# Hybrid decoder step on one core: a norm's factor moved behind the matmuls, raw rows ahead of it, at the first and second norm, and half-size blocks in the DeltaNet inverse

## The chip, the cores and the metric

One Trainium2 chip, one core. The metric is the device time of one execution in microseconds (us); the time before is the median of three runs. All times of engines below come from one profiled execution. The engines are TensorE (PE; its weight loads are PEld), VectorE (DVE), ScalarE (ACT), GpSimd (POOL) and SyncE (SP, which here mostly starts transfers); "ACTq", "DVEq" and the like are an engine's own sequencer.

## What is computed

The reference runs one decoder layer over 1024 new tokens of a prompt and 8 x 4 sampled tokens, 1056 tokens in all, with 1024 features:

```python
xn = rmsnorm(x, g_norm_mix)                 # x * rsqrt(mean(x*x) + EPS) * g
proj = xn @ w_in                            # conv b/c/h, q/k/v, z, a, b, two gates
...
a_mat = m + jnp.eye(C, dtype=m.dtype)       # per chunk of 64 tokens and head, unit lower triangular
sol = lax.linalg.triangular_solve(a_mat, rhs, left_side=True, lower=True, unit_diagonal=True)
...
h = x + (gate_a * y_a + gate_b * y_b) @ w_o
h = h + peer(rmsnorm(h, g_norm_ffn), w_query, sub_keys, expert_u, expert_v)
```

`a_raw` and `b_raw` are columns of `proj`, from which the decay and beta of a Gated DeltaNet with 4 heads of 128 features are made; q, k and v go through a short causal convolution first. `peer` multiplies the second norm's output by `w_query`, scores it against keys, and picks experts.

## The kernel before

Everything stands with features on the 128 partitions: 1024 features are KD = 8 chunks `k`, and a row of a chunk holds the 1056 tokens, so that a chunk of the residual `HID` is 128 x 1056. Products are in full float32 by three products of a high and a low part: `XH`/`XL` for the rows, `WH`/`WL` for the weights, XH x WH + XL x WH + XH x WL. A **unit** is one block of 128 output columns: 8 chunks x 3 products x 3 thirds of 352 tokens = 72 matmuls into three PSUM banks, with two sets of banks in turn (`products`, its matmul is L369 in the profile). The weights of a unit are split by ScalarE (`split_hi`, L351) and VectorE (`split_lo`, L356) while another unit runs. The program of each engine is written out by hand in order; engines meet by semaphores.

The RMS norm ahead of the projection (N_MIX) and of the query product (N_FFN) goes like this. ScalarE squares each chunk (`rms_square`, L398), VectorE adds (`rms_add`, L408), TensorE sums over partitions with a matrix of ones (`rms_pe`, L425), ScalarE makes the factor `rn` by Ln and Exp (`rms_act`, L413, L415). Then per chunk VectorE writes `xt = HID * gain * rn` (L1680), ScalarE rounds it to `XH` (`norm_act`, L433) and VectorE subtracts for `XL` (L1674). `keep_busy` (L420) are TensorE matmuls whose sums nobody reads, around the sums. `pair_products` (L387) then runs the first two units chunk by chunk together as chunks become ready. Behind the first norm this pair is the one of a and b ("AB") and the first q unit; ScalarE empties AB's banks (`ab_evac`, L826 to L829) and q's (L847 to L850). The third unit reuses AB's banks and waits for `free_q`. Ahead of the second norm stand the 8 W_o units, whose sums VectorE adds to the residual (L1976); behind it the query units, emptied by ScalarE into `qst` and `qrow` (L1071, L1072).

The DeltaNet stage works on four pairs of 128-token tiles (`u` = 0, 1, four heads each) and a last tile of the samples. Each 128 x 128 block holds two chunks of 64 tokens, and the inverse of its triangular matrix is made by doubling: at each of six levels x = BT x TM (`dn_level_x`), t = X x TTR (`dn_level_t`), both by `mm4` (L1300), an update TTR - t on VectorE (L1799), a new mask BT (L1795), and r, a transpose (`turn`, L1308) of TTR that ScalarE copies to TM (L938). X goes back through ScalarE (L934). In between stand matmuls of the gate projection, `g_fill` (L1326), so many parts as a table gives for each step; a part is 8 matmuls, and three parts a third of a gate unit that ScalarE copies out (`gst`, L889):

```python
G_PAIR = [("c0", 2), ("c1", 1), ("p0", 2), ("p1", 2)]
G_PAIR += [("r00", 2), ("r01", 0)]
for l in range(1, LEVELS):
    G_PAIR += [(f"x{l}0", 1), (f"x{l}1", 0), (f"t{l}0", 0), (f"t{l}1", 0 if l < LEVELS - 1 else 1)]
    if l < LEVELS - 1:
        G_PAIR += [(f"r{l}0", 1), (f"r{l}1", 0)]
```

Here "c" stands ahead of a pair's preparation, "p" ahead of `dn_pairs` (first products of a tile), "r0", "x", "t", "r" ahead of the steps of those names. The rows of tokens that `dn_pairs` needs come back through DRAM by a DMA of POOL's queue (`DN<-token_rows`).

## Time and profile before

| | us |
|---|---|
| median of 3 runs | 3402.99 (3402.82 to 3405.4) |
| profiled execution, its time | 3412.07 |
| its span | 3410.2 |
| TensorE busy | 3289.5 (96%) |
| VectorE busy | 2551.9 (75%) |
| ScalarE busy | 1045.2 (31%) |
| GpSimd busy | 982.2 (29%) |

### The profile page before, as it was taken

The page shows a single profiled execution, that of the slowest core. Times are in us where ns is not written, and L with a number is a line of the kernel's source. Part 1 is how long each engine was busy: PE and PEld are TensorE (multiplying, and loading weights), DVE is VectorE, ACT ScalarE, POOL GpSimd, SP SyncE. Part 2 cuts the span into 40 slices and gives each one's busy share as a digit, 9 for nine tenths or more (in the row PEclk, how much of TensorE's full clock was granted, in tenths as well). Part 3 has the DMA queues.
Part 4 walks back from the last instruction along what each step waited for, and adds up shares of the span by engine and source line. Part 5 has one row for each costly group of instructions (what it writes and reads, how often), then busy time and mean ns, then how long its engine had stood idle before and what let it go on. Part 6 is the DMA issues. An engine that isn't in the chain of part 4 may idle for free.

```text
span 3410.2 us, 56095 instructions
## 1 busy us (share of the span) xinstructions
PE 3289.5 (96%) x21094; PEld 3227.4 (95%) x21094; DVE 2551.9 (75%) x4907; ACT 1045.2 (31%) x1392; POOL 982.2 (29%) x794
## 2 busy tenths in 40 slices
PE   7999999999999999998998999999999999999996
PEld 6989999999999999998997999999999999999996
DVE  5554342334441799999997999999999999999996
ACT  5753332312322322324452222222222222222222
POOL 0000000000000211110004555555555555555550
PEclk9999999999999999999998999999999999999998
DMA  3111112212322333337899999999999999998992
GB/s 111 38 59 51 53 55 72 71 43 94 122 66 94 110 109 108 105 108 223 265 270 342 342 320 322 327 341 325 319 328 339 326 317 330 338 328 316 329 326 103
DMA packets 305789, 702.78 MB, mean 206 GB/s; under 512 B 24240, under 2 KB 124604, under 8 KB 304640
## 3 DMA queue, kind: packets, MB, share of 16 engines
q0 software_dynamic: 100032, 367.33, 29.7%
q1 hardware_dynamic: 104112, 276.89, 24.2%
q10 hardware_dynamic: 101520, 56.89, 5.5%
q8 instruction: 79, 1.29, 0.2%
q14 instruction: 46, 0.38, 0.0%
HBM read 608.76 MB, written 92.25 MB: 206 GB/s over the span
## 4 chain that ended last, share of the span: by engine, by line
PE 77%; DVE 16%; DMA 2%; DVEq 2%; ACT 1%; issue 1%; ACTq 0%; SPq 0%; POOL 0%; POOLq 0%; PEldq 0%
PE PS L1630 30%; PE PS L369 16%; PE PS L1613 14%; PE PS L1326 5%; PE PS L1300 4%; DVE HOTG L2153 3%; PE PS L1544 3%; DVE HOT L2149 1%; PE PS L387 1%; DVE HOT L2150 1%; DVE fold L2081 1%; DVE besti L2025 1%; DVE sc L2016 1%; DVE besti L2017 1%; DVEq L2079 1%
## 5 line engine op out<-in xcount | busy, mean ns | idle before, releaser
L1630 PE MATMUL PS<-AH,VH 128*128 128x368 f32 x2048 | 514.4, 332 | 16.8 <-DVE VL L2176 11.3
L1630 PE MATMUL PS<-AH,VL 128*128 128x368 f32 x2048 | 515.3, 332 | 0.0
L790 POOL DMA_INDIRECT SLOT<-rows_u,EID x256 | 343.6, 1342 | 594.5 <-DVE XLF L2192 265.8
L1630 PE MATMUL PS<-AL,VH 128*128 128x368 f32 x2048 | 510.3, 330 | 0.0
L790 POOL DMA_INDIRECT SLOT<-rows_v,EID x256 | 330.8, 1292 | 210.4 <-DVE SLOT L2183 172.1
L1630 PEld LDWEIGHTS PS<-AH,VH 128*128 128x128 f32 x2048 | 365.7, 189 | 18.8 <-DVE VL L2176 12.5
L1630 PEld LDWEIGHTS PS<-AL,VH 128*128 128x128 f32 x2048 | 366.8, 189 | 0.0
L1630 PEld LDWEIGHTS PS<-AH,VL 128*128 128x128 f32 x2048 | 366.2, 189 | 0.0
L1165 ACT ACTIVATE VH<-VRAW 128x512 fp32r<-128x512 f32 x256 | 157.9, 628 | 566.5 <-PE PS L1630 565.7
L2192 DVE SCALAR_TENSOR_TENSOR XLF<-SLOT,GA,XLF 128x1024 f32<-128x1024 f32 x256 | 327.9, 1281 | 0.5 <-DMA SLOT<-rows_v,EID 0.3
L2183 DVE SCALAR_TENSOR_TENSOR SLOT<-SLOT,XHF 128x1024 f32<-128x1024 f32 x256 | 312.2, 1221 | 8.9 <-DMA SLOT<-rows_u,EID 8.9
L2265 DVE TENSOR_TENSOR HID<-HID,PS 128x736 f32<-128x736 f32 x256 | 235.8, 921 | 99.6 <-PE PS L1630 98.7
L1544 PE MATMUL PS<-XH,WH 128*128 128x368 f32 x1024 | 265.9, 338 | 16.5 <-DVE WL L1990 16.5
L1544 PE MATMUL PS<-XL,WH 128*128 128x368 f32 x1024 | 262.7, 335 | 0.0
L1544 PE MATMUL PS<-XH,WL 128*128 128x368 f32 x1024 | 262.4, 335 | 0.0
L1613 PE MATMUL PS<-XH,WH 128*128 128x368 f32 x1024 | 256.1, 331 | 3.6 <-DVE WL L2164 3.6
L1613 PE MATMUL PS<-XH,WL 128*128 128x368 f32 x1024 | 257.2, 332 | 0.0
L1613 PE MATMUL PS<-XL,WH 128*128 128x368 f32 x1024 | 254.2, 329 | 0.0
L369 PE MATMUL PS<-XH,WH 128*128 128x352 f32 x984 | 216.9, 328 | 2.4 <-ACTq L829 1.3
L369 PE MATMUL PS<-XH,WL 128*128 128x352 f32 x984 | 212.5, 323 | 0.0
L369 PE MATMUL PS<-XL,WH 128*128 128x352 f32 x984 | 212.3, 324 | 0.0
L1544 PEld LDWEIGHTS PS<-XH,WH 128*128 128x128 f32 x1024 | 182.4, 190 | 21.8 <-DVE WL L1990 20.4
(346 smaller groups left out, 6330.3 us busy)
## 6 DMA issues: line engine op xcount, KB each, us to landing
RAW<-experts_u SPq DMA_DIRECT2D x128, 512.0 KB, 6.3
VRAW<-experts_v SPq DMA_DIRECT2D x256, 256.0 KB, 5.8
gate_matrices<-stg ACTq DMA_DIRECT2D x21, 2048.0 KB, 10.3
GW<-gate_matrices SPq DMA_DIRECT2D x96, 384.0 KB, 7.1
RAW<-weights SPq DMA_DIRECT2D x69, 512.0 KB, 3.6
activations<-AS SPq DMA_DIRECT2D x64, 368.0 KB, 2.5
AS<-activations SPq DMA_DIRECT2D x64, 368.0 KB, 3.0
GW<-gate_matrices SPq DMA_DIRECT2D x32, 320.0 KB, 6.0
```

Source lines behind the costliest of these rows:

```text
L369: mm = pe.matmul(PS[:, 3 * s + t, 0:TH], w[:, slot, k * P:k * P + P], x[:, k - base, t * TH:t * TH + TH], start=(k == chunks[0] and n == 0 ...
L790: pool.indirect_dma_start(out=SLOT[n % NSLOT][:, :], out_offset=None, in_=table, in_offset=bass.IndirectOffsetOnAxis(ap=ids, axis=0)).then ...
L1165: act.activation(VH[:, d % 2, :], VRAW[:, d % 4, :], ACT.Copy).then_inc(v_hi, 1)
L1300: ins = pe.matmul(out(h), lhs(h), rhs(h), start=start, stop=stop)
L1326: mm = pe.matmul(PS[:, 7, 0:TH], w[:, slot, k * P:k * P + P], x[:, k, t * TH:t * TH + TH], start=n == 0, stop=n == 3 * KD - 1)
L1544: mm = pe.matmul(e_bank(slot, t), w[:, slot, k * P:k * P + P], x[:, k, T0 + t * CH:T0 + t * CH + CH], start=(k == 0 and p == 0), stop=(k = ...
L1613: mm = pe.matmul(PS[:, 2 * c + t, 0:CH], w[:, c, k * P:k * P + P], x[:, k, T0 + t * CH:T0 + t * CH + CH], start=(k == 0 and p == 0), stop= ...
L1630: mm = pe.matmul(PS[:, 4 + 2 * (d % 2) + t, 0:CH], w[:, d % 2, c * P:c * P + P], x[:, c, t * CH:t * CH + CH], start=(c == 0 and n == 0), s ...
L2153: ins = dve.tensor_tensor(HOTG[:, s % 2, k], HOT2[:, s % 2], row(2 + k), ALU.mult)
L2183: dve.scalar_tensor_tensor(out=rows, in0=rows, scalar=1.0, in1=x, op0=ALU.mult, op1=ALU.mult, accum_out=SD[:, j:j + 1]).then_inc(sp_use, 1)
L2192: dve.scalar_tensor_tensor(out=total, in0=rows, scalar=GA[:, j:j + 1], in1=total, op0=ALU.mult, op1=ALU.add).then_inc(sp_use, 1)
L2265: dve.tensor_tensor(row, row, dset(2 + d % 2), ALU.add).then_inc(acc_done, 1)
```

## The change

Three things are changed.

First norm: the pair of AB and the first q unit takes rows times gain without the factor ("raw"), ScalarE writes the high part (`raw_high`) and VectorE the low part (`raw_low`). The sums over partitions are two matmuls of 512 tokens and one of 32 (`rms_pe_wide`, `rms_pe_rest`) in two other banks, amid the pair. The factor is multiplied in where the banks are emptied, on VectorE (`first_ab`, `first_q`). Behind the raw rows the scaled rows are made for all later units: even chunks by GpSimd (`scaled_even`), odd ones by VectorE (`scaled_odd`) into a buffer `xq` of two rows, split by `scaled_high` and `scaled_low`. `x_used` counts chunks that the pair no longer needs. There are 3 filler matmuls instead of 15.

Second norm: the same, with raw rows of chunks 0 to 6 prepared while the last W_o unit runs; the pair of query units follows that unit without fillers, and VectorE empties it times the factor (`query_rows`).

DeltaNet: TTR, TM and X are treated as two 64 x 64 blocks on the diagonal (LO, HI) for levels 1 to 5, and the 64 x 64 corner at level 6; r is a product with the identity. ScalarE evicts the LO block of X and both of TM, VectorE the HI block of X. The table of fill parts is changed.

```diff
+        def pair_products(pe, first, base, lead, ahead):
             both = KD - 3
-            order = [(k, s) for k in range(both) for s in (first, 1 - first)]
+            order = [(k, s) for s in (first, 1 - first) for k in range(lead)]
+            order += [(k, s) for k in range(lead, both) for s in (first, 1 - first)]
             order += [(k, s) for s in (first, 1 - first) for k in range(both, KD)]
             for k, s in order:
                 if s == first:
                     pe.wait_ge(xl_done, base + k + 1)
+                if (k, s != first) in ahead:
+                    ahead[k, s != first]()
                 for n in range(3):
                     for t in range(3):
                         w, x = ((WH, XH), (WH, XL), (WL, XH))[n]
@@ -388,6 +396,8 @@
                                        x[:, k, t * TH:t * TH + TH], start=(k == 0 and n == 0), stop=(k == KD - 1 and n == 2))
                 if k == KD - 1:
                     mm.then_inc(unit_done, 1)
+                elif s != first:
+                    mm.then_inc(x_used, 1)
...
+        def raw_high(act, k, col):
+            act.activation(XH[:, k, :], HID[:, k, :], ACT.Copy, scale=gain(col, k)).then_inc(xh_done, 1)
+        def raw_low(dve, k, col, base):
+            dve.wait_ge(xh_done, base + k + 1)
+            dve.scalar_tensor_tensor(out=XL[:, k, :], in0=HID[:, k, :], scalar=gain(col, k), in1=XH[:, k, :].bitcast(F32),
+                                     op0=ALU.mult, op1=ALU.subtract).then_inc(xl_done, 1)
...
+        def scaled_even(pool, r, base):
+            pool.wait_ge(rms_rn, r + 1)
+            for k in range(0, KD, 2):
+                if k >= 2:
+                    pool.wait_ge(xl_done, base + KD + k - 1)
+                pool.tensor_tensor(xq[:, 0, :], HID[:, k, :], rn[:, :], ALU.mult).then_inc(xp_done, 1)
...
+        def scaled_high(act, r, k, col, used, unit):
+            if k % 2:
+                act.wait_ge(xt_done, KD // 2 * r + k // 2 + 1)
+            else:
+                act.wait_ge(xp_done, KD // 2 * r + k // 2 + 1)
+            if k < KD - 1:
+                act.wait_ge(x_used, used + k + 1)
+            else:
+                act.wait_ge(unit_done, unit)
+            act.activation(XH[:, k, :], xq[:, k % 2, :], ACT.Copy, scale=gain(col, k)).then_inc(xh_done, 1)
+        def scaled_low(dve, k, col, base):
+            dve.wait_ge(xh_done, base + KD + k + 1)
+            dve.scalar_tensor_tensor(out=XL[:, k, :], in0=xq[:, k % 2, :], scalar=gain(col, k),
+                                     in1=XH[:, k, :].bitcast(F32), op0=ALU.mult, op1=ALU.subtract).then_inc(xl_done, 1)
...
-        G_PAIR = [("c0", 2), ("c1", 1), ("p0", 2), ("p1", 2)]
-        G_PAIR += [("r00", 2), ("r01", 0)]
+        G_PAIR = [("c0", 3), ("c1", 0), ("p0", 0), ("p1", 3)]
+        G_PAIR += [("r00", 3), ("r01", 0)]
...
-        G_FIRST = [("q0", 3), ("q1", 3), ("c0", 2)]
+        G_FIRST = [("q0", 3), ("q1", 3), ("c0", 0)]
...
-            G_FIRST + G_PAIR[1:] if i == 0 else G_PAIR if i < NPAIR else G_LAST)]
+            G_FIRST + G_PAIR[1:5] + [("r01", 3)] + G_PAIR[6:] if i == 0 else G_PAIR if i < NPAIR else G_LAST)]
...
-            keep_busy(pe, 6, 7)
-            rms_pe(pe, N_MIX, rn)
-            keep_busy(pe, 9, 7)
-            pe.wait_ge(rms_rn, N_MIX + 1)
+            keep_busy(pe, 3, 7)
+            rms_pe_wide(pe, N_MIX)
             pe.drain().then_inc(l2_mm, 2)
-            pe.wait_ge(lo_done, 2)
-            pair_products(pe, 0, 0)
-            def qkv_unit(i, r, between=None):
+            pe.wait_ge(lo_done, 1)
+            pair_products(pe, 0, 0, 1, {(0, True): lambda: pe.wait_ge(lo_done, 2),
+                                        (1, False): lambda: rms_pe_rest(pe, N_MIX)})
...
+            def block4(out_lo, out_hi, lhs, rhs):
+                for h in range(H):
+                    ins = pe.matmul(bank(out_lo)[LO, h, LO], lhs[LO, h, LO], rhs(h)[LO, LO], start=True, stop=True)
+                    if out_hi is not None:
+                        ins = pe.matmul(bank(out_hi)[HI, h, HI], lhs[HI, h, HI], rhs(h)[HI, HI], start=True, stop=True)
+                return ins
+            def dn_block_r(u, ready, both):
+                pe.wait_ge(dn_t, ready)
+                block4(3 * u + 1, 3 * u + 2 if both else None, dnh(u, TTR), lambda h: const("ident")).then_inc(dn_tr, 1)
+            def dn_block_x(u, n, nb):
+                pe.wait_ge(dn_b, nb)
+                pe.wait_ge(dn_tm, n)
+                block4(3 * u, 3 * u + 2, dnh(u, BT), lambda h: dnh(u, TM)[:, h, :]).then_inc(dn_x, 1)
+            def dn_block_t(u, n, nv):
+                pe.wait_ge(dn_xs, n)
+                pe.wait_ge(dn_xv, nv)
+                block4(3 * u + 2, 3 * u, dnh(u, X), lambda h: dnh(u, TTR)[:, h, :]).then_inc(dn_tt, 1)
...
-            keep_busy(pe, 5, 7)
-            pe.wait_ge(free_h, KD + 2)
-            rms_pe(pe, N_FFN, rn)
-            keep_busy(pe, 9, 7)
-            pe.wait_ge(rms_rn, N_FFN + 1)
-            pe.wait_ge(lo_done, B_WQ + 2)
-            pe.wait_ge(free_w, 2)
-            pair_products(pe, 1, KD)
-            with pe.Fori(1, HP // 2) as i:
+                    o_unit(i, r)
+            o_unit(KD // 2 - 1, 0)
+            o_unit(KD // 2 - 1, 1, x_used)
+            def second_query():
+                pe.wait_ge(lo_done, B_WQ + 2)
+                pe.wait_ge(free_h, KD + 2)
+            pe.wait_ge(lo_done, B_WQ + 1)
+            pe.wait_ge(free_h, KD + 1)
+            pair_products(pe, 1, 2 * KD, 3, {(0, True): second_query,
+                                             (1, True): lambda: rms_pe_wide(pe, N_FFN),
+                                             (3, False): lambda: rms_pe_rest(pe, N_FFN)})
...
+            def scaled(r, col, base, at_k, between):
+                for k in range(0, KD, 2):
+                    scaled_odd(dve, r, k + 1)
+                    scaled_low(dve, k, col, base)
+                    if k == at_k:
+                        between()
+                    scaled_low(dve, k + 1, col, base)
...
+            def first_ab():
+                split_lo(dve, 3, 0)
+                dve.wait_ge(unit_done, filled(B_AB))
+                dve.wait_ge(free_q, 2)
+                dve.tensor_tensor(thirds(abx[:, :]), pset(0, 32 + H), thirds(rn[0:32 + H, :]), ALU.mult).then_inc(free_q, 1)
+            scaled(N_MIX, S_MIX, 0, 6, first_ab)
...
+            def dn_block_update(u, n):
+                dve.wait_ge(dn_tt, n)
+                for half, at_bank in ((LO, 3 * u + 2), (HI, 3 * u)):
+                    part = dnh(u, TTR)[half, :, half]
+                    ins = dve.tensor_tensor(part, part, bank(at_bank)[half, :, half], ALU.subtract)
+                ins.then_inc(dn_t, 1)
...
+            def query_rows(j):
+                dve.wait_ge(unit_done, filled(unit_of(B_WQ + j)))
+                dve.wait_ge(free_w, 2 + j)
+                dve.tensor_tensor(qst[:, j, :], PS[:, 3 * (1 - j), 0:P], rn[:, 0:P], ALU.mult)
+                dve.tensor_tensor(thirds(qrow[:, j, :]), pset(1 - j), thirds(rn[:, :]), ALU.mult).then_inc(free_w, 1)
+            def first_query():
+                split_lo(dve, B_WQ + 3, B_WQ % 2)
+                query_rows(0)
+            scaled(N_FFN, S_FFN, 2 * KD, 2, first_query)
```

VectorE's order at the first norm (WL is a weight split; XL, xq, xt rows as above; in_w: gains loaded), before:

```order
L356 TENSOR_TENSOR WL<-RAW,WH 128x1024 [waits hi_done] x2
L1680 SCALAR_TENSOR_TENSOR xt<-HID,SW,rn 128x1056 [waits rms_rn,in_w]
L1680 SCALAR_TENSOR_TENSOR xt<-HID,SW,rn 128x1056
L1674 TENSOR_TENSOR XL<-xt,XH 128x1056 [waits xh_done]
L1680 SCALAR_TENSOR_TENSOR xt<-HID,SW,rn 128x1056
L1674 TENSOR_TENSOR XL<-xt,XH 128x1056 [waits xh_done]
```

and with the change (the rows left out go on like the two above them):

```order
L461 SCALAR_TENSOR_TENSOR XL<-HID,SW,XH 128x1056 [waits xh_done,in_w]
L358 TENSOR_TENSOR WL<-RAW,WH 128x1024 [waits hi_done] x2
L461 SCALAR_TENSOR_TENSOR XL<-HID,SW,XH 128x1056 [waits xh_done] x7
L487 TENSOR_TENSOR xq<-HID,rn 128x1056 [waits rms_rn]
L503 SCALAR_TENSOR_TENSOR XL<-xq,SW,XH 128x1056 [waits xh_done] x2
...
L503 SCALAR_TENSOR_TENSOR XL<-xq,SW,XH 128x1056 [waits xh_done]
L358 TENSOR_TENSOR WL<-RAW,WH 128x1024 [waits hi_done]
L1857 TENSOR_TENSOR abx<-PS,rn 36x1056 [waits free_q,unit_done]
L503 SCALAR_TENSOR_TENSOR XL<-xq,SW,XH 128x1056 [waits xh_done]
L1865 TENSOR_TENSOR pad<-PS,rn 128x704 [waits unit_done,newq_set]
```

The multiplications by the factor and the split of the next unit's weights now stand behind the low parts of scaled rows. GpSimd's transfer of `hist` (L736) stands behind its four products, where it was first.

TensorE's order in one level of the inverse (L1326 is gate fill; DN_79 to DN_80 are the heads' blocks of tiles), before:

```order
L1326 MATMUL PS<-XH,WL 128x352
L1300 MATMUL PS<-DN_79 128x128 [waits dn_tm,dn_b]
L1300 MATMUL PS<-DN_79 128x128 x3
...
L1300 MATMUL PS<-DN_79 128x128 [waits dn_xs]
L1300 MATMUL PS<-DN_79 128x128 x3
L1300 MATMUL PS<-DN_80,DN_79 128x128 [waits dn_xs]
L1300 MATMUL PS<-DN_80,DN_79 128x128 x3
L1326 MATMUL PS<-XH,WH 128x352 [waits g_evac,lo_done]
...
L1308 MATMUL PS<-C,DN_79 128x128 [waits dn_t]
L1308 MATMUL PS<-C,DN_79 128x128 x3
```

and with the change (one row is one matmul, here too; L1447 is gate fill):

```order
L1447 MATMUL PS<-XL,WH 128x352
L1469 MATMUL PS<-DN_81 64x64 [waits dn_tm,dn_b]
L1471 MATMUL PS<-DN_81 64x64
...
L1469 MATMUL PS<-DN_81 64x64 [waits dn_xv,dn_xs]
L1471 MATMUL PS<-DN_81 64x64
...
L1469 MATMUL PS<-DN_82,DN_81 64x64 [waits dn_xv,dn_xs]
L1471 MATMUL PS<-DN_82,DN_81 64x64
...
L1447 MATMUL PS<-XH,WL 128x352
...
L1469 MATMUL PS<-C,DN_81 64x64 [waits dn_t]
L1471 MATMUL PS<-C,DN_81 64x64
```

Every step has twice the matmuls on a quarter of the array each; the fill stands where it stood.

TensorE's order at the second norm (L369 is the last W_o unit), before:

```order
L369 MATMUL PS<-XH,WL 128x352 x3
...
L420 MATMUL PS<-C 128x352 x5
L425 MATMUL PS<-rn,C 128x352 [waits rms_sum,free_h]
L425 MATMUL PS<-rn,C 128x352 x2
L420 MATMUL PS<-C 128x352 x9
L387 MATMUL PS<-XH,WH 128x352 [waits free_w,xl_done,lo_done,rms_rn]
```

and with the change (L395 is the pair):

```order
L371 MATMUL PS<-XH,WL 128x352 x3
L395 MATMUL PS<-XH,WH 128x352 [waits xl_done,free_h,lo_done]
...
L395 MATMUL PS<-XH,WH 128x352 [waits xl_done]
...
L395 MATMUL PS<-XH,WH 128x352 [waits free_h,lo_done]
...
L467 MATMUL PS<-rn,C 128x512 [waits rms_sum]
L467 MATMUL PS<-rn,C 128x512
...
L472 MATMUL PS<-rn,C 128x32 [waits rms_ln,xl_done]
```

The fillers are gone, and the sums stand behind the pair's first chunks.

## Rows read from the trace of the kernel before

**Rows 1.** The page's first line, and its chain by engine (shares of the span).
```profile
span 3410.2 us, 56095 instructions
...
PE 77%; DVE 16%; DMA 2%; DVEq 2%; ACT 1%; issue 1%; ACTq 0%; SPq 0%; POOL 0%; POOLq 0%; PEldq 0%
```

**Rows 2.** Chain, first norm and projection: start us, us, what.
```profile
16.77 5.71 PE PS L420 x12
...
24.30 1.05 ACT rn L413
...
31.72 19.07 PE PS L387 x117
...
51.07 5.29 ACTq L829
...
56.50 11.88 PE PS L369 x72
...
82.43 11.64 PE PS L369 x72
```

**Rows 3.** The same chain, second norm.
```profile
1000.57 1.27 DVE HID L1976
...
1014.05 23.41 PE PS L387 x144
1037.46 69.94 PE PS L369 x432
```

**Rows 4.** The same chain, start of the DeltaNet stage.
```profile
217.46 7.88 DMA DN<-token_rows
...
242.33 3.63 PE PS L1300 x32
245.96 1.29 PE PS L1326 x8
247.25 0.87 PE PS L1308 x8
```

**Rows 5.** Timeline, first norm: start us, us, engine, line, operation; in brackets idle before.
```profile
25.37 1.28 ACT L415 ACT_TABLE_LOAD   x1
26.66 1.08 ACT L415 ACTIVATE rn<-rn 128x1056 f32<-128x1056 f32 x1
...
32.91 1.25 DVE L1674 TENSOR_TENSOR XL<-xt,XH 128x1056 fp32r<-128x1056 f32 x1
33.03 1.09 ACT L433 ACTIVATE XH<-xt 128x1056 fp32r<-128x1056 f32 x1 [1.51 <-DVE xt L1680]
...
34.26 1.32 DVE L1680 SCALAR_TENSOR_TENSOR xt<-HID,SW,rn 128x1056 f32<-128x1056 f32 x1
```

**Rows 6.** GpSimd's products: ns min/median/max, first and last start us, form.
```profile
L758 POOL TENSOR_TENSOR WL<-RAW,WH x29: 2354/2395/3068, 1110.3 to 1515.2; 128x1024 fp32r<-128x1024 f32 x29
```

**Rows 7.** Windows: us, then PE, PEld, DVE, ACT, POOL busy; granted clock.
```profile
224.65:242.33 17.68, 14.73 (x98) 14.43 (x99) 10.02 (x21) 9.41 (x25) 0.00 (x0) 0.90 0.07 24
231.80:235.70 3.90, 3.89 (x17) 3.90 (x18) 0.00 (x0) 1.06 (x1) 0.00 (x0) 0.56 0.12 46
```

**Rows 8.** Timeline of TensorE in the expert stage: 64-row tiles amid full ones.
```profile
1188.20 0.50 PE L1544 MATMUL PS<-XH,WL 128*128 128x368 f32 x2
1188.62 2.06 PE L1514 MATMUL PS<-KEYS,qst 64*128 64x128 f32 x32
1190.61 0.60 PE L1544 MATMUL PS<-XH,WH 128*128 128x368 f32 x2
1191.04 0.50 PE L1544 MATMUL PS<-XL,WH 128*128 128x368 f32 x2
```

**Rows 9.** Groups by form, 384.0 to 463.3: busy us, mean ns of one, idle before.
```profile
L1799 DVE TENSOR_TENSOR DN<-DN,PS 128x512 f32<-128x512 f32 x12 | 8.2, 685 | 24.0 <-PE PS L1300 24.0
...
L934 ACT ACTIVATE DN<-PS 128x512 f32<-128x512 f32 x12 | 7.2, 597 | 7.6 <-PE PS L1300 7.6
```

**Rows 10.** Waits, same stretch: waiter, releaser: us in all, times, longest.
```profile
PE PS L1326 <- ACT gst L889: 2.0, 2, 1.3
```

**Rows 11.** Timeline in the last W_o unit.
```profile
992.83 1.22 DVE L356 TENSOR_TENSOR WL<-RAW,WH 128x1024 fp32r<-128x1024 f32 x1
```

More of the change, by code:

```diff
@@ L357, in split_lo, with products @@
                               ALU.subtract).then_inc(lo_done, 1)
-        def products(pe, slot, s, xh, xl, chunks=range(KD), base=0, ready=None, between=None):
+        def products(pe, slot, s, xh, xl, chunks=range(KD), base=0, ready=None, between=None, used=None):
             steps = [(k, n, t) for k in chunks for n in range(3) for t in range(3)]
@@ L426, in rms_pe, with gain @@
             mm.then_inc(rms_mm, 1)
-        xt_done, xh_done, xl_done = sem("xt_done"), sem("xh_done"), sem("xl_done")
-        def norm_act(act, base):
-            for k in range(KD):
-                act.wait_ge(xt_done, base + k + 1)
-                act.activation(XH[:, k, :], xt[:, k % 2, :], ACT.Copy).then_inc(xh_done, 1)
+        xt_done, xp_done, xh_done, xl_done, x_used = (sem(n) for n in ("xt_done", "xp_done", "xh_done", "xl_done", "x_used"))
+        def gain(col, k):
+            return SW[:, col + k:col + k + 1]
@@ new lines, in raw_high, with rms_pe_wide @@
+        def raw_high(act, k, col):
[4 more added lines that the diff above has]
+                                     op0=ALU.mult, op1=ALU.subtract).then_inc(xl_done, 1)
+        def rms_pe_wide(pe, r):
+            pe.wait_ge(rms_sum, (KD + 2) * (r + 1))
+            for b in range(2):
+                mm = pe.matmul(PS[:, 6 + b, :], const("ones"), rn[:, 512 * b:512 * b + 512], start=True, stop=True)
+            mm.then_inc(rms_mm, 1)
@@ L840, in qkv_act @@
                 s = 1 - r
-                if not last:
+                if not last and not first:
                     split_hi(act, r, 16 * i + 32, 2 * i + (r + 2))
@@ L1059, in _, with o_act @@
-            split_hi(act, (B_WQ + 1) % 2, 16 * ((B_WQ + 1) // 2 + 1), filled(unit_of(B_WQ - 1)))
-            rms_act(act, N_FFN)
-            act.drain().then_inc(free_w, 2)
-            norm_act(act, KD)
+            def o_act(i, r, before=None):
+                nxt = B_O + r + 1
+                split_hi(act, nxt % 2, 16 * i + 16 * (nxt // 2 + 1), 2 * i + filled(unit_of(B_O) + r - 1))
+                if before is not None:
+                    before()
+                act.wait_ge(free_h, 2 * i + (r + 3))
+                rms_square(act, HID[:, ds(2 * i + r, 1), :].rearrange("p n t -> p (n t)"), 2 * i + r, r,
+                           N_FFN, sqb)
@@ new lines, in o_last @@
+            def o_last():
+                for k in range(KD - 1):
+                    act.wait_ge(x_used, KD - 1 + k + 1)
+                    raw_high(act, k, S_FFN)
+                split_hi(act, (B_WQ + 1) % 2, 16 * ((B_WQ + 1) // 2 + 1), filled(unit_of(B_WQ - 1)))
+            with act.Fori(0, KD // 2 - 1) as i:
+                for r in range(2):
+                    o_act(i, r)
+            o_act(KD // 2 - 1, 0)
+            o_act(KD // 2 - 1, 1, o_last)
+            raw_high(act, KD - 1, S_FFN)
@@ L1505, in _ @@
                     pe.wait_ge(free_w, 2 * i + (r + 1))
-                    products(pe, 1 - r, 1 - r, XH, XL).then_inc(unit_done, 1)
+                    products(pe, 1 - r, 1 - r, XH, XL, ready=(xl_done, 3 * KD) if i == 1 and r == 0 else None
+                             ).then_inc(unit_done, 1)
             def sel_scores(n):
@@ L1978, in _, with o_raw @@
+            def o_raw():
+                for k in range(KD - 1):
+                    raw_low(dve, k, S_FFN, 2 * KD)
+            with dve.Fori(0, KD // 2 - 1) as i:
+                for r in range(2):
+                    o_sum(i, r)
                     rms_add(dve, 2 * i + r, r, N_FFN, sqb, rn)
-            dve.drain()
+            o_sum(KD // 2 - 1, 0)
+            rms_add(dve, KD - 2, 0, N_FFN, sqb, rn)
+            o_sum(KD // 2 - 1, 1, o_raw)
             split_lo(dve, B_WQ + 2, (B_WQ + 1) % 2)
-            norm(HID, N_FFN, S_FFN, KD)
@@ L1983, in _ @@
+            def first_query():
+                split_lo(dve, B_WQ + 3, B_WQ % 2)
+                query_rows(0)
+            scaled(N_FFN, S_FFN, 2 * KD, 2, first_query)
+            query_rows(1)
+            for j in range(2, HP - 1):
                 split_lo(dve, B_WQ + j + 2, (B_WQ + j + 1) % 2)
```

270 lines of the change are left out of this document (179 added, 91 removed).

## The prediction, written before the changed kernel was run

> **What bounds the kernel now.** I read the page's first line and its chain first: the span is 3410.2 us, and 77% of the chain that ended last is TensorE [rows 1]. Time is therefore won where TensorE waits or computes less, in three places. Around the first norm, the chain [rows 2] goes from twelve filler matmuls at 16.77 over the factor (24.30) to the first pair of units, which starts at 31.72 only, because every row needs the factor first; a unit behind it takes 11.64, or 11.64/8 = 1.455 per chunk, and the unit at 56.50 waits for ScalarE's three gate evictions (5.29). Around the second norm [rows 3] it is the same: the last W_o sum at 1000.57, the pair at 1014.05. In the DeltaNet stage each doubling level is on the chain with 1.29 of gate fill, 3.63 of x and t products, 1.29 of fill and 0.87 of r [rows 4]: 7.08 a level, TensorE without a break, so fewer or cheaper passes there count in full.
>
> **First norm: +4.2.** Durations are those of [rows 5]: Copy 1.09, table load 1.28, Exp 1.08, the scaling on VectorE 1.32 (1.24 from start to start where it runs back to back), the subtraction 1.25. None shows Copy with a factor or the scaling that subtracts; I take them at these prices (at nothing less, since the elements are the same; at most one more pass of 1.3, which would move both sides of the first pair alike). TensorE: fewer fillers end near 20.3, the wide sums near 22.1, and the first chunk of AB starts there, of q behind it; the rest sum lies behind Ln at 25.05. After that 14 of 16 chunk-units at 1.455 follow and are paced by TensorE, since raw rows come every 1.32: the pair ends at 25.3 + 14 x 1.455 = 45.65, where it ended at 31.72 + 16 x 1.455 = 55.0 [rows 2]. The factor is there at 28.2 (27.8 before). So 9.35 are gained there.
>
> They are lost behind it. GpSimd may write the scaled rows only after the last raw low part (near 35.6 on VectorE). Two chunks then go round one buffer: GpSimd product, ScalarE high part, VectorE low part, and only then the next product. GpSimd's product of 1024 columns takes 2.395 [rows 6], so 2.47 for 1056; with 0.15 to wake, 1.09, 1.31 and two hops of 0.05 a round is 5.1. Low parts of chunks 0, 2, 4, 6 end at 40.7, 45.8, 50.9, 56.0. The weight split for the next unit stands on VectorE behind that of chunk 6 (57.25), and the multiplication that empties AB's banks behind the split (58.5); the unit waits for both. It starts at 58.7 instead of 56.50: +2.2. TensorE is then idle for 13 us. In the stretch from 224.65 TensorE waited 2.95 in all, and for 3.9 behind the last of these waits the granted clock was 0.56, so most of it was at 1.2 and not at 2.4 GHz [rows 7]; half of four microseconds lost is **+2.0** (bounds: 0.2, as in the unit of 11.88 that followed a short wait [rows 2], and 3 if the climb is longer). Softplus on ScalarE, behind 58.5, ends near 70, under the end of the unit at 72.3. Behind it TensorE is busy throughout, so +4.2 stays.
>
> **DeltaNet: -18.1.** Per pair of tiles, pairs 2 to 4:
> - x and t: 24 steps of 8 passes at 3.63/32 = 0.113, 21.8. New: 20 block steps of 16 passes on 64x64 and 4 corner steps of 8. A pass with half the columns is taken at half, 0.057, and two blocks in different halves of rows and columns at the same time, 0.028: 0.454 a step, 10.9. No row shows a 64x64 pass. The nearest is a stretch where 32 passes of 64-row tiles, halves in turn, took 2.06 [rows 8], 0.064 each against 0.113: two ran at once. Bounds: 0.454, and 0.907 if they run one by one. I take the low end: **-10.9**.
> - r: 12 steps of 0.435 (0.87/2, a pass each) become matmuls of two passes, 10 block steps and 2 half ones at 0.454: **+0.2**.
> - Between full-array fill and blocks the array changes its tiling 13 times there and back (r0, six of x and t, five of r, one fill inside the last t). From 1188.20 to 1191.04 [rows 8] are 2.84: four full matmuls of 0.167 (0.67), 32 passes two at a time (16 x 0.113 = 1.80), leaves 0.37, say 0.4 there and back: **+5.2**. Bounds: 0.1 (hidden, below) and 0.5.
> - Waits. Before, x of the second tile (0.907) hid the eviction of the first, 0.597 [rows 9] with hops of 0.25. Now 0.454 must hide the eviction of half the columns, some 0.36 by the step from 1.09 for 1056 to 0.597 for 512, and the hops: 0.2 each in six levels, and 0.35 more in the two where ScalarE first copies a gate third: **+1.9**. The two updates of 64 rows (0.685 for a whole one, [rows 9]) lie behind the fill of 1.29. The stall of 0.5 for a weight split at level 3 goes: **-0.5**.
> - Start: the fill is now three parts, none, none, three, so a gate third ends with a group and TensorE no longer waits for its copy behind ScalarE's decays, 2.0 in two waits [rows 10]: **-2.0**.
>
> Sum -6.1 a pair, 6.3 a level instead of 7.08. Tiling against the trace: the 0.4 stands on one place in the rows, where a mode is entered and left once. The Trainium skill, "TensorEngine Tiling (Array Packing)", section "Tiling Modes", says that a change of the tiling mode drains TensorE, while tiles of one mode work independently; the first speaks against this change, the second for it. The trace agrees with both, with its 0.37 and its 2.06; with the second alone the sum for this stage would be some -39, with the first alone +31.
>
> The first pair is apart. No copy was waited for there, so its levels give -4.1. Five parts of fill (6.45) that ran while the tokens' rows came by DMA (217.46 for 7.88, [rows 4]) now stand behind them. From 224.65 to 242.33 TensorE was idle 2.95, and slow for 3.9 [rows 7]; some 4.1 of this is now covered by the parts, and the longer idle stretch ahead costs one more climb of the clock, 2.0. So +4.3, and +0.2 for the pair. 3 x -6.1 + 0.2 = **-18.1** (bounds -39 and +31, above).
>
> **Second norm: -8.4.** Raw rows of chunks 0 to 6 are prepared while the last W_o unit runs. The weight split ends at 994.05 [rows 11], then seven low parts at 1.24 end at 1002.8, so the last W_o sum (1.27) is at 1002.75 instead of 1000.57, squares and sums behind it. TensorE meanwhile runs three chunks of the second unit of the pair, 1000.35 to 1004.7, waits 0.55, then the other; wide and rest sums lie inside; the pair ends at 1026.2 instead of 1037.4. The factor is there at 1014.5. The scaled rounds of 5.1 give low parts 0, 2, 4, 6 at 1019.6, 1024.7, 1031.4 (the weight split and the first query's two multiplications, 2.8, stand behind chunk 2 on VectorE), 1036.4. Unit 3 of this stage starts at 1027.5, halts per chunk, and ends at 1039.4 instead of 1048.95; the next waits for the second query's multiplications and its split (1040.5) and ends at 1052.25, where [rows 3] put it at 1037.46 + 2 x 11.64 = 1060.7: **-8.4**. From there on TensorE is without a break both times. Bounds: -12 (no wait from the scaled rounds) and -4 (rounds of 6, a clock that falls in the halts).
>
> **Sum:** 4.2 - 18.1 - 8.4 = -22.3. The profiled execution took 3412.07 for a span of 3410.2, so one with the change 3389.8; it lies 9.1 above the median of the runs, 3402.99, which gives 3380.7, **3381**.
>
> **Rivals.**
> 1. The blocks run one by one. Then a block step is 0.907: x and t +9.0, r +4.5, waits -1.2 per pair, so +6.2 for pairs 2 to 4 and +12.5 for the first, B +31 instead of -18: +27, **3430**, slower. It decides from the price of one step: 0.1 on a step is 30 x 0.1 x 4 = 12, so at 0.64 nothing is left of the gain. For it: no diagonal pair of blocks is in the trace. Against: the 2.06 of [rows 8]. 13%.
> 2. Between these, blocks that overlap in part (0.6 to 0.68), or that the evictions hold up (three on ScalarE and two on VectorE where one was): within 0.2%, **3400**. 12%.
> 3. The change of tiling is hidden, since the wait for an eviction lies at the same place: 0.1 instead of 0.4, 13 x 0.3 x 4 = 15.6 more, **3365**. For it: in [rows 8] nothing was waited for. Against: a step there begins behind fill that had no wait. 13%.
> 4. GpSimd is held back by VectorE. Its products took 2.354 to 3.068 [rows 6]; at 3.1 four of them cost 2.6 in each norm, +5.2, **3386**. For it: VectorE works in the whole stretch. Against: the median. It is a part of the forecast's case, one in four of it. The Trainium skill, "GPSIMD Engine Reference", section "1. Specifications", says that GpSimd shares its SBUF ports with VectorE when this has two SBUF inputs, as here; the longest of [rows 6] would agree.
> 5. The clock falls in the DeltaNet stage, as it did at 231.8: at 0.56 for a tenth of some 310 us it costs 14 and more, **3395 to 3420**. For it: 0.56 after an idle stretch [rows 7]. Against: no wait of that length arises inside the levels. 7%.
>
> **Numbers.** The forecast has 55% with -10 to -33 (3370 to 3393), rivals 13, 12, 13 and 7 as above. A measurement here can tell about 0.2%, 6.8 us. Faster by more: 55 + 13 and 2 of rival 2 and 5, 70%; within: 12%; slower: 13 and 5, 18%. The range from 3360 to 3412 leaves out most of rival 1, and the outer edges of 3 and 5: two in ten.
>
> **What will show it.** First pair of units: start near 22, end near 46, next unit near 58.7 at a low clock. Levels: 16 passes of a block step in 0.45, fill to fill 6.3; if 0.9, rival 1. A gap of some 0.2 ahead and behind of each block group; if none, rival 3. GpSimd's products 2.47 or 3.1. Second norm: pair from 1000 less what came before, unit 3 with halts, and 8.4 between the ends of unit 4. The prediction would be wrong above all by the price of a 64x64 pass, which no row of before has.

## The result, and the profile after

The changed kernel takes 3394.47 us (median of 9 runs, 3392.45 to 3396.98); the kernel before took 3405.37 beside it (9 runs, 3402.51 to 3411.35). The ratio is 0.9965 with an interval of 0.9956 to 0.9973: 0.35% faster. The forecast was 22.3 us less; measured are 10.9 between the medians. The profiled execution of the changed kernel lies at its median, 3394.47; its page begins:

```profile
span 3392.7 us, 58455 instructions
```

The chain at the first norm, beside [rows 2] (start us, us, what):

```profile
22.55 3.12 PE PS L395 x18
...
35.85 2.48 POOL xq L480
...
40.97 3.48 POOL xq L480
...
47.08 3.42 POOL xq L480
...
59.03 1.23 DVE WL L358
...
61.50 13.34 PE PS L371 x72
...
88.88 11.64 PE PS L371 x72
```

The pair starts 9.2 earlier than before, and the third unit 5.0 later (61.50 for 56.50); the unit that [rows 2] had at 82.43 stands at 88.88. GpSimd's first product takes 2.48, as forecast, and each of the three behind it about a microsecond more. The timeline of both engines shows why (start us, us, engine, line, operation; in brackets the idle time before):

```profile
35.85 2.46 POOL L480 TENSOR_TENSOR xq<-HID,rn 128x1056 f32<-128x1056 f32 x1 [35.28 <-DVE XL L461]
35.87 3.56 DVE L487 TENSOR_TENSOR xq<-HID,rn 128x1056 f32<-128x1056 f32 x1
...
39.57 2.55 DVE L503 SCALAR_TENSOR_TENSOR XL<-xq,SW,XH 128x1056 fp32r<-128x1056 f32 x2
...
40.97 3.47 POOL L480 TENSOR_TENSOR xq<-HID,rn 128x1056 f32<-128x1056 f32 x1 [2.65 <-DVE XL L503]
...
42.21 3.34 DVE L487 TENSOR_TENSOR xq<-HID,rn 128x1056 f32<-128x1056 f32 x1
```

At 35.85 GpSimd is first and takes 2.46; VectorE's product of the same size, 0.02 behind it, takes 3.56 where it takes 1.26 alone (below), and ends 1.1 after GpSimd's. At 40.97 VectorE is amid its two low parts (to 42.12); GpSimd's product takes 3.47 and ends at 44.44, 2.3 behind them. So each ends behind the other's instruction by nearly what it takes alone (1.1 of 1.26, and 2.3 of 2.46), as if it waited until that whole instruction is over. The Trainium skill, "SBUF — State Buffer", section "SBUF: two separate sides", says this: the ports that VectorE (with two inputs in SBUF) and GpSimd share are locked for a whole instruction, and the loser blocks. The trace agrees, with 3.56 and 3.47.

Behind the idle stretch the third unit has half the clock for 3.5 us (columns as in [rows 7]):

```profile
61.50:65.00 3.50, 3.50 (x13) 3.50 (x14) 2.94 (x5) 3.48 (x4) 0.47 (x3) 0.54 0.39 139
```

In the DeltaNet stage blocks run two at a time, each pair of passes 0.058 from the next (a step of 16 passes in 0.467). The lines are the way from gate fill into blocks and back:

```profile
404.49 0.32 PE L1447 MATMUL PS<-XH,WH 128*128 128x352 f32 x1
404.74 0.27 PE L1469 MATMUL PS<-C,DN 64*64 64x64 f32 x1
404.74 0.27 PE L1471 MATMUL PS<-C,DN 64*64 64x64 f32 x1
404.85 0.22 PE L1469 MATMUL PS<-C,DN 64*64 64x64 f32 x1
404.85 0.22 PE L1471 MATMUL PS<-C,DN 64*64 64x64 f32 x1
404.90 0.22 PE L1469 MATMUL PS<-C,DN 64*64 64x64 f32 x1
...
405.67 0.22 PE L1471 MATMUL PS<-C,DN 64*64 64x64 f32 x1
405.82 0.43 PE L1447 MATMUL PS<-XL,WH 128*128 128x352 f32 x1
406.08 0.32 PE L1447 MATMUL PS<-XH,WL 128*128 128x352 f32 x1
```

The first pass starts 0.25 behind the start of the last fill matmul, the second pair of passes 0.11 behind the first, and the fill 0.15 behind the last pass. In the kernel before, where the whole array runs on both sides, a product starts 0.16 behind the last fill matmul and the fill 0.03 behind the last product. So there and back costs 0.26: 0.09, 0.05 and 0.12. (The first fill matmul takes 0.25 to the next one in both kernels.) One pair of tiles, from its last fill of 24 matmuls to the next one's, took 79.3 before and takes 73.9 (columns as in [rows 7]). In the kernel before:

```profile
379.30:458.60 79.30, 76.85 (x586) 75.70 (x586) 33.12 (x59) 29.66 (x60) 2.15 (x4) 1.00 0.17 55
```

In the changed kernel:

```profile
380.70:454.60 73.90, 71.98 (x876) 67.12 (x874) 37.93 (x77) 28.56 (x70) 2.13 (x4) 1.00 0.18 59
```

TensorE is busy 4.9 less, idle 1.9 for 2.45, at full clock. At the second norm, beside [rows 3] (chain):

```profile
987.98 5.92 PE PS L395 x36
...
1001.45 3.54 POOL xq L480
...
1007.63 3.48 POOL xq L480
...
1030.78 58.54 PE PS L371 x360
```

From the end of the last W_o unit (987.98) to the end of the query units (1089.32) it is 101.3; before it was 1107.40 - 1000.42 = 107.0. So 5.6 are gained there.

The two profiled executions are 17.5 apart, the medians 10.9. A second profile of the kernel before (first experiment) has a span of 3403.9, in the middle of its runs. Against it the changes, stage by stage from the pieces of the chain, are:

| stretch | ends in the second profile of before | ends in the changed kernel | difference in length | forecast |
|---|---|---|---|---|
| to the first gate fill | 207.09 | 213.13 | +6.0 | +4.2 |
| four pairs of tiles | 538.12 | 528.65 | -15.5 | -18.1 |
| sample tile, to the next unit | 619.97 | 611.98 | +1.5 | 0 |
| other units and W_o | 994.49 | 987.98 | +1.5 | 0 |
| second norm and query units | 1101.47 | 1089.32 | -5.6 | -8.4 |
| experts, to the end | 3403.9 | 3392.7 | +0.9 | 0 |

The first line varies between executions: over all profiles of this study, the first gate fill starts between 206.7 and 210.7 with the first norm as before (five profiles) and between 213.1 and 214.4 with the changed one (four, without the run of fillers and the runs with rows on VectorE).

### The profile page after: what moved, and what is told of

Same layout as the page of the kernel before. It is cut to its first block, busy times and chain, and to the rows that moved or that the text cites. A ratio compares the mean times of both kernels' runs of the same rounds, so it can differ in the third digit from the quotient of the medians.

```text
span 3392.7 us, 58455 instructions
## 1 busy us (share of the span) xinstructions
PE 3256.2 (96%) x22194; PEld 3184.3 (94%) x22194; DVE 2597.8 (77%) x4995; ACT 1055.9 (31%) x1443; POOL 1008.8 (30%) x802
## 4 chain that ended last, share of the span: by engine, by line
PE 75%; DVE 17%; DMA 3%; DVEq 2%; issue 2%; ACT 1%; POOL 1%; ACTq 0%; SPq 0%; POOLq 0%; PEldq 0%
PE PS L1795 30%; PE PS L371 16%; PE PS L1778 14%; PE PS L1447 5%; DVE HOTG L2388 3%; PE PS L1709 3%; PE PS L1421 2%; DVE HOT L2384 1%; DVE HOT L2385 1%; PE PS L1469 1%; DVE fold L2316 1%; DVE besti L2260 1%; DVE sc L2251 1%; DVE besti L2252 1%; DVEq L2314 1%
## 6 DMA issues: line engine op xcount, KB each, us to landing
GW<-gate_matrices SPq DMA_DIRECT2D x96, 384.0 KB, 7.2
```

## The experiments

**The kernel before, again**, with nothing edited.

> This is the kernel before, unchanged, profiled a second time. The first profile of it took 3412.07, the median of its nine runs is 3405.37, and the two profiles differ by 17.5 in span while the medians differ by 10.9. Theory (the profiled execution of before was a slow one somewhere): the second profile is near 3405 and lies within 1 us of the first up to the end of the query units at 1107, the rest of the difference lying in the expert stage or at a place where the clock climbs (231.8, 553). Rival (the expert stage gives back what the stages before gain): the second profile has the same stages, 2303 us from 1107 to the end, and the time is 3410 or more.

Measured: 3405.89, ratio 0.9999 (0.9989 to 1.0008). The second profile agrees with the first to within 0.5 up to the end of the four pairs (538.19 and 538.12) and in the expert stage, and differs by 4.2 in the sample tile and 1.7 behind it. The window from 555 to 560 of the first profile (the granted clock is the figure behind the five engines' busy times):

```profile
555.00:560.00 5.00, 4.45 (x20) 3.54 (x20) 1.41 (x2) 0.46 (x1) 0.00 (x0) 0.50 0.21 36
```

and the same window of the second:

```profile
555.00:560.00 5.00, 4.45 (x31) 3.94 (x31) 1.41 (x2) 0.46 (x1) 0.00 (x0) 1.00 0.41 111
```

So behind the same wait of TensorE for a transfer the clock fell in one execution and not in the other. The profiled execution from which my rows were read had lost some 6 us there, at one of the two places that the theory named.

**The DeltaNet part alone**: the kernel before with blocks and new table, both norms as before.

```diff
-                    dn_level_r(u, P, 2 * LEVELS * i + (u + 1))
+                    dn_block_r(u, 2 * LEVELS * i + (u + 1), True)
```

> The DeltaNet part alone (blocks and the new fill table), both norms as before. By the two traces the four pairs give +0.5, -5.5, -5.5, -5.5 and the last tile -2.7, so theory: -16 to -19 against before, 3386 to 3389, ratio 0.995. Rival (part of what is gained is given back in the expert stage, whatever stage gained it): -10, ratio 0.997.

Measured: 3392.0, ratio 0.9948 (0.9934 to 0.9961), -17.7 by the ratio (the medians are 15.1 apart). The theory held, and the rival's 0.997 lies outside the interval. Pairs 2 to 4 take 73.8 here too.

**Both norms, without the DeltaNet part**: the changed kernel with full blocks and the old table.

```diff
-                    dn_block_r(u, 2 * LEVELS * i + (u + 1), True)
+                    dn_level_r(u, P, 2 * LEVELS * i + (u + 1))
```

> Both norms changed, the DeltaNet part as before. By the two traces the first norm loses 6.45 and the second gains 5.6, so theory: +1, 3404 to 3408, ratio 1.000, no change to be told. Rival (the norms as I forecast them, +4.2 and -8.4): -4, ratio 0.9988.

Measured: 3408.14, ratio 1.0001 (0.9992 to 1.0010). The theory held: the two norms together bring nothing, as what the second gains the first loses. The rival's 0.9988 lies outside the interval.

**Scaled rows on VectorE alone**, in both norms:

```diff
-                pool.tensor_tensor(xq[:, 0, :], HID[:, k, :], rn[:, :], ALU.mult).then_inc(xp_done, 1)
+            dve.tensor_tensor(xq[:, 0, :], HID[:, k, :], rn[:, :], ALU.mult).then_inc(xp_done, 1)
...
                 for k in range(0, KD, 2):
+                    scaled_even(dve, r, k)
                     scaled_odd(dve, r, k + 1)
```

> The changed kernel, with the even scaled rows made by VectorE and not by GpSimd in both norms; everything else stands. Theory (a product on GpSimd and one on VectorE hold each other up: rounds of 6.1 where 5.1 was forecast, and VectorE alone needs 1.25 + 1.25 + 1.31 + 1.31 = 5.1 a round): the third unit starts near 57.6 instead of 61.5, the fourth query unit near 1027.5 instead of 1030.8 less what came before, 6 to 7 us less in all, ratio to before 0.9945. Rival (GpSimd is slow by itself, or VectorE becomes the bound): rounds of 6 or more, no change to the changed kernel, ratio 0.9965.

Measured: 3388.61, ratio 0.9943 (0.9929 to 0.9957), some 7 less than the changed kernel, as the theory said; the rival's 0.9965 lies outside the interval. VectorE's timeline:

```profile
36.98 1.26 DVE L479 TENSOR_TENSOR xq<-HID,rn 128x1056 f32<-128x1056 f32 x1
38.34 1.26 DVE L486 TENSOR_TENSOR xq<-HID,rn 128x1056 f32<-128x1056 f32 x1
39.52 2.65 DVE L502 SCALAR_TENSOR_TENSOR XL<-xq,SW,XH 128x1056 fp32r<-128x1056 f32 x2
42.26 1.26 DVE L479 TENSOR_TENSOR xq<-HID,rn 128x1056 f32<-128x1056 f32 x1
```

One engine with all four instructions needs 5.28 a round (36.98 to 42.26); two engines that share them needed 6.1 (40.97 to 47.08). The third unit starts at 59.03 (forecast in this run 57.6). At the second norm the fourth query unit starts 39.4 behind the last W_o unit instead of 42.8; its start in the chain, where the pair starts at 989.51:

```profile
1028.86 31.17 PE PS L371 x191
```

The gate stage (the first gate fill) starts at 211.3, which is 4.2 later than in the second profile of before, and the second norm with its query units takes 97.9 for 107.0, which is 9.1 less. With this one thing mended the two norms come out near the forecast's +4.2 and -8.4.

**The third unit's needs moved ahead** (on the last version): ScalarE's split at chunk 2 instead of 5, Abs, Relu and Sigmoid between the rows, and

```diff
-            scaled(N_MIX, S_MIX, 0, 6, first_ab)
+            scaled(N_MIX, S_MIX, 0, 2, first_ab)
...
-            qkv_dve(0, 0, False)
             dve.wait_ge(ab_a, 1)
...
+            qkv_dve(0, 0, False)
```

> The kernel with scaled rows on VectorE alone, and with the three things that the third unit waits for moved ahead on their engines: the split of its weights and the multiplication that empties AB's banks behind the low part of chunk 2 instead of chunk 6 (the high part of the split behind chunk 2 on ScalarE), Abs, Relu and Sigmoid in ScalarE's idle time between the rows, and the last step of the decay ahead of the first convolution on VectorE. Theory (the order on VectorE holds the third unit, not the scaled rows themselves): it starts near 47.5 instead of 59.0 and runs as chunks come, ends near 60.5, TensorE then waits for the decay until 64, and the fourth unit starts near 68 instead of 76.8: 8 us less than without these moves, ratio to before 0.992. Rival (VectorE is the bound: the convolutions behind are later by what was moved ahead): the fourth unit or the sums behind it wait instead, 0 to 3 us less, ratio 0.994.

Measured: 3386.06, ratio 0.9940 (0.9926 to 0.9953). The rival's price held: the third unit starts at 48.17 instead of 59.03, and the gate stage at 211.0 instead of 211.3: what was won at the third unit was lost ahead of the fourth. The chain names what came late next:

```profile
58.76 3.49 POOLq L736
...
76.31 7.76 PE PS L371 x36
```

GpSimd sent the convolution's history before it reported its buffer zeroed, and the fourth unit's weights were split behind the first convolution. It is this order that binds, and not VectorE as a whole, as the rival had it: with the order mended, the last two experiments have the gate stage at 207.7 and 204.2.

**The old table of fill parts** in the changed kernel (the first pair's parts too):

```diff
-        G_PAIR = [("c0", 3), ("c1", 0), ("p0", 0), ("p1", 3)]
-        G_PAIR += [("r00", 3), ("r01", 0)]
+        G_PAIR = [("c0", 2), ("c1", 1), ("p0", 2), ("p1", 2)]
+        G_PAIR += [("r00", 2), ("r01", 0)]
```

> The changed kernel with the table of fill parts of before (2, 1, 2, 2, 2, and for the first pair 2 parts ahead of its preparation), blocks and both norms as changed. Theory (my terms of the table: 2.0 less per pair for the copies no longer waited for, 4.3 more in the first pair): pairs 2 to 4 take 75.9 instead of 73.9 and the first pair is 4 shorter, +2 in all, ratio to before 0.997. Rival (the table carries more of the gain, because without it blocks wait at the pair's start): pairs of 77 or more, +6 and up, ratio 0.9985.

Measured: 3407.45, ratio 1.0000 (0.9991 to 1.0009). Pairs of 79.0, 77.6 and 79.2: the rival, and more than that, as its 0.9985 lies outside the interval too. With the old table the blocks bring 0.8 a pair. Its waits of TensorE in the pair of 77.6 (waiter, releaser: us in all, times, longest):

```profile
PE PS L1469 <- DVE DN L1980: 2.1, 2, 2.0
PE PS L1447 <- ACT gst L976: 2.0, 2, 1.3
PE PS L1469 <- ACT DN L1021: 0.5, 2, 0.3
```

Those of the changed kernel's pair of 73.9:

```profile
PE PS L1469 <- DVE DN L1980: 0.9, 2, 0.7
PE PS L1469 <- ACT DN L1021: 0.5, 2, 0.3
PE PS L1469 <- ACT DN L1031: 0.2, 1, 0.2
```

The copies that the table was to free are there (2.0, [rows 10]), and a second wait of the same size that I had not seen: the first level's X is copied in half by VectorE (L1980), and VectorE is then still at the pair's start.

**Fillers in the idle stretch** behind the first pair of units, in the changed kernel:

```diff
                                         (1, False): lambda: rms_pe_rest(pe, N_MIX)})
+            keep_busy(pe, 46, 7)
```

> The changed kernel with 46 filler matmuls, whose sums nobody reads, behind the first pair of units, where TensorE is idle for 15 us. Theory (the idle stretch costs 2 us of clock in the unit behind it, which took 13.34 instead of 11.64): the unit starts at 61.5 as before and takes 11.7, 1.7 us less up to the fourth unit, too little for the total to tell. Rival (the unit is slow for another reason, such as waits for single chunks): it still takes 13 or more.

Measured: 3406.44, ratio 0.9996 (0.9987 to 1.0005). I had taken a filler for one pass of 0.3; it is two, and the 46 ran until 73.4, 12 longer than the wait. So the total says nothing, but the unit behind them does (chain):

```profile
73.39 11.65 PE PS L371 x72
```

The window over the last of the fillers and its start:

```profile
72.96:76.46 3.50, 3.50 (x23) 3.39 (x22) 0.93 (x2) 2.70 (x5) 0.00 (x0) 1.00 0.00 0
```

The unit takes 11.65 at a clock of 1.00, where it was 13.34 with 0.54: the idle stretch costs 1.7, as the theory said.

**First norm as before**, DeltaNet as changed, second norm with scaled rows on VectorE:

```diff
-            rms_pe_wide(pe, N_MIX)
+            rms_pe(pe, N_MIX, rn)
+            keep_busy(pe, 9, 7)
...
-            scaled(N_MIX, S_MIX, 0, 6, first_ab)
+            norm(HID, N_MIX, S_MIX, 0)
```

> First norm as in the kernel before; DeltaNet as changed; second norm as changed, with all scaled rows on VectorE. Theory (the parts add): the DeltaNet part alone gave -17.7 by its ratio of 0.9948, the second norm 5.65 by the traces and 3.5 more without GpSimd, so -27 against before, 3380, ratio 0.992. Rival (gains ahead of the expert stage are partly given back): -20, ratio 0.994.

Measured: 3385.14, ratio 0.9945 (0.9931 to 0.9958): the medians differ by 22.7. The theory's 0.992 lies outside the interval, the rival's 0.994 inside, but not for the rival's reason: the expert stage takes 2301.1 in this profile and 2302.4 in the second one of before, so nothing is given back there. What is lacking is mostly 2.1 ahead of the gate stage (209.2 for 207.1) and 3.4 in the sample tile and the units behind it. Its third unit started at 58.99, in the same code where 56.50 and 56.83 were seen; in five profiles with the first norm as before it starts between 56.2 and 59.0, in four with the changed one (fillers apart) between 61.4 and 62.0. The loss at the first norm is thus 2.4 to 5.8 at that place.

**The new table alone**, in the kernel before (the first pair's parts too):

```diff
-        G_PAIR = [("c0", 2), ("c1", 1), ("p0", 2), ("p1", 2)]
-        G_PAIR += [("r00", 2), ("r01", 0)]
+        G_PAIR = [("c0", 3), ("c1", 0), ("p0", 0), ("p1", 3)]
+        G_PAIR += [("r00", 3), ("r01", 0)]
```

> The kernel before with the new table of fill parts alone; full blocks, both norms as before. With the old table the changed kernel's pairs 2 to 4 took 79.0, 77.6 and 79.2 and gained nothing; with the new one 73.85. Theory (the table is worth the 2.0 that full blocks wait at a pair's start, and nothing more, since TensorE is idle for only 2.4 of 79.3 there): pairs of 77.3 to 78.5, first pair 0 to 4 longer, 0 to -4 in all, ratio 0.999 to 1.000. Rival (the table by itself carries the gain of the DeltaNet part): pairs of 75 or less, ratio 0.996.

Measured: 3406.61, ratio 0.9999 (0.9990 to 1.0007). Pairs 2 to 4 take 76.8, with TensorE idle for 0.5; the first pair is 5.5 longer than in the second profile of before. So the table by itself brings 2.5 a pair, 2.0 of it idle time, a little more than the theory's 0.8 to 2.0, and loses more in the first pair than the theory's 0 to 4. The rival's 75 is not reached.

```profile
385.80:462.60 76.80, 76.34 (x587) 75.72 (x586) 33.20 (x59) 29.65 (x60) 2.15 (x4) 1.00 0.18 57
```

**The old table, and the decay products behind the first level** on VectorE:

```diff
-                for u in range(2):
-                    dn_decay(u, 2 * i + (u + 1), P, ds(2 * P * i + P * u, P))
                 g_lows(i, "p1")
...
+                        if l == 1:
+                            for u in range(2):
+                                dn_decay(u, 2 * i + (u + 1), P, ds(2 * P * i + P * u, P))
```

> The changed kernel with the old table, and VectorE's two decay products of a tile (4 x 0.6 a pair) moved from ahead of the first level to behind its update. Theory (with blocks, half of X is copied by VectorE, so the first level now waits for what stands on VectorE at a pair's start; the table hides that behind fill): the wait of 2.1 at the first level goes, pairs take 76.5 to 77 instead of 78.6, 7 less than with the old table alone, ratio 0.998. Rival (the copies of gate thirds are what the table removes): pairs of 78 or more, ratio 1.000.

Measured: 3397.88, ratio 0.9969 (0.9956 to 0.9981); pairs of 76.0 or 76.1. The theory held: moving four instructions brings 2.6 a pair. The wait for VectorE's copy shrinks from 2.1 to 0.3, the one for the gate copies stays:

```profile
PE PS L1447 <- ACT gst L976: 2.0, 2, 1.3
PE PS L1469 <- ACT DN L1021: 0.8, 2, 0.5
PE PS L1469 <- DVE DN L1980: 0.3, 2, 0.2
```

**All of it together**: new table, decay products late, rows on VectorE, and the first norm's order mended:

```diff
-            pool.dma_start(hist[:, :, :, :], histq).then_inc(hist_in, 16)
             pool.memset(pad[:, :, 0:HQ], 0.0)
             pool.drain().then_inc(newq_set, 2)
+            pool.dma_start(hist[:, :, :, :], histq).then_inc(hist_in, 16)
...
+            split_lo(dve, 4, 1)
             qkv_dve(0, 0, False)
-            qkv_dve(0, 1)
             dve.wait_ge(ab_p, 1)
...
+            qkv_dve(0, 1, False)
```

> All that the runs point to: the new table, the decay products behind the first level, scaled rows on VectorE alone in both norms, and at the first norm the third unit's weights, AB's banks and the decay early as before in this study, with the transfer of the convolution's history behind the zeroing of its buffer on GpSimd, the fourth unit's split ahead of the first convolution on VectorE and ScalarE, and the copies of the gates ahead of the second convolution. Theory (what held the fourth unit until 76.3 was this order): the fourth unit starts near 70, 2 to 4 less than in the kernel before; DeltaNet pairs of 73; second norm as without GpSimd: -28 to -32, ratio 0.991 to 0.992. Rival (VectorE is the bound of the projection's start, whatever the order): the gate stage starts no earlier than 209, ratio 0.994.

Measured: 3384.89, ratio 0.9929 (0.9917 to 0.9942). The gate stage starts at 207.7, before the rival's 209, and pairs take 73.5. But the fourth unit starts at 72.6 and not near 70, and the forecast of 0.991 to 0.992 lies at the lower edge of the interval; the rival's 0.994 lies inside it. TensorE waits 4.0 for the decay and then runs slowly, at a granted clock of 0.58 over the first 6.42 (chain, the small matmuls of the gates and the half unit behind them):

```profile
66.14 6.42 PE PS L1381 x36
72.56 8.19 PE PS L371 x36
```

**The same with 7 fillers in that wait:**

```diff
             qkv_unit(0, 1, ready=(xl_done, KD))
+            keep_busy(pe, 7, 7)
             pe.wait_ge(ab_v, 1)
```

> The best version so far with 7 filler matmuls (0.59 each) behind the third unit, where TensorE waited 4.3 us for the decay and was then slow: 36 small matmuls took 6.42 instead of 4.0, the half unit behind them 8.19 instead of 7.3. Theory (the wait costs clock behind it): the small matmuls start at 66.1 as before, take 4.0, and the fourth unit starts near 70: 2 to 3 less up to the gate stage, too little for the ratio to tell (0.9929, perhaps 0.992). Rival (the unit's second half waits for VectorE anyway): the sums behind the half stay at 80.7, nothing less.

The chain at the same place:

```profile
61.76 4.14 PE PS L442 x14
65.90 3.87 PE PS L1382 x36
69.77 7.52 PE PS L371 x36
```

Measured: 3377.2 (5 runs, 3376.58 to 3378.9), ratio 0.9913 (0.9900 to 0.9927): the fastest version, 31 below the kernel before beside it, though its interval overlaps that of the run without fillers. The gate stage starts 3.5 earlier (204.2), a little more than the theory's 2 to 3; in its profile the sample tile was also 4.5 shorter, with a granted clock of 1.00 between 540 and 552 where the run without fillers has 0.65.

## Why the prediction was right in direction and wrong in size

- **First norm, +4.2, measured +6.0.** The pair's early start was right, and so was what undoes it: the chain of scaled rows, the split and the AB multiplication behind chunk 6, and the clock behind the idle stretch (+2.0, measured 1.7). The step that failed is "GpSimd's product of 1024 columns takes 2.395, so 2.47 for 1056 ... a round is 5.1". The first round is 5.1; the others, in which a VectorE instruction with two inputs in SBUF is under way when the product starts, are 6.1. This was my rival 4, which I had counted as one case in four of the forecast. That its price of 2.6 came near (61.5 for 58.7) is partly luck: it counted four products at 0.6 more, and three took 1.0 more. The +6.0 is one profile against one; the places of the gate stage in all profiles give 2.4 to 7.8.
- **Second norm, -8.4, measured -5.6.** The same step: the unit behind waits until 42.8 instead of the forecast 40.2 after the last W_o unit. With the rows on VectorE it is 39.4. That run shows that this step, and not the rest of the two sums, was wrong: there the norms come to +4.2 and -9.1.
- **DeltaNet, -18.1, measured -15.5.** A block step of 0.454 measured 0.467, two at a time, and the change of tiling there and back 0.26 instead of 0.4. TensorE's work per pair fell by 4.9, forecast 5.5; which of the small terms took up the rest was not separated. A pair gains 5.5 instead of 6.1, three times, and the first pair lost 1.0 instead of 0.2. That the sum came so near is luck, as two terms were mis-sized and cancel: I gave the new table 2.0 and the blocks 4.1 a pair without it; measured are 4.8 and 0.8. Taken the other way round, the table alone brings 2.5 and the blocks behind it 3.0, so each is worth 2.2 more with the other. The step that failed is the wait of 0.2 a level for the eviction of X: a copy given to VectorE stands behind all that VectorE still has to do at a pair's start, and the first level waited 2.1 for it.
- **The rest, 0, measured +3.9.** I took everything outside the three stages as equal. The sample tile and the units with W_o have +1.5 each. In the changed kernel the granted clock fell there behind a wait for a transfer (0.76 from 540 to 545, 0.57 from 812 to 816); in the second profile of before it is 1.00 at both places, and in the first it falls at both. Of the four profiles with full blocks one has both falls, of the ten with blocks nine have; the table alone has none. So these 3.0 may belong to the blocks, but with one profile of each kernel and no run that takes the cause apart this stays open. The 0.9 of the expert stage was not traced.
- Of the rivals, blocks that run one by one (0.058 a pair of passes), a hidden change of tiling (0.26, where it said 0.1) and a clock that falls inside the levels (1.00 over the pair) did not happen. Rival 2's evictions that hold the blocks up are there, but at the pair's start, and the new table hides most of that wait (2.1 without it, 0.9 with it).

The three terms missed by 1.8, 2.8 and 2.6, all to the same side, and the 3.9 of the rest came on top: 11.1 of the 22.3.

## What to carry to other kernels

Before work is shared between VectorE and GpSimd, add up one engine's time for all of it: here 5.28 for one against 6.1 for two. When a step is cut to a fraction of its time, look at the start of the stage, where queues are long: the smaller blocks gained 0.8 a pair until fill covered the engine that had got a new job (3.0 beyond the fill's own 2.5), or until work was moved from in front of that job (2.6 more). And take two profiles of the kernel before and see which stretches differ, as the sum can be no better than that difference.

## What the runs showed that I had not expected

GpSimd and VectorE hold each other up both ways: a VectorE product of 1.26 took 3.56 behind a GpSimd one, a GpSimd product of 2.46 took 3.47 behind VectorE. A wait of 4.0 us of TensorE cost 3.2 more behind it (6.42 + 8.19 at a clock that had fallen, against 3.87 + 7.52), and 7 matmuls whose sums nobody reads took that back.
